# Closing transposes as accumulating identity products, and opening weight slabs and input in more DMAs

### What is the reference?

```python
def first_block(x, c, ...):
    c_act = jax.nn.silu(c)
    for l in range(DEPTH):                       # DEPTH = 2
        mod = c_act @ w_mod[l] + b_mod[l]
        sh1, sc1, g1, sh2, sc2, g2 = [m[:, None, :] for m in jnp.split(mod, 6, axis=-1)]
        h = _rms(x, ln1[l]) * (1 + sc1) + sh1
        x = x + g1 * _mixing(h, ...)
        h = _rms(x, ln2[l]) * (1 + sc2) + sh2
        x = x + g2 * _swiglu(h, ...)
    return x

def second_block(x, c, ...):
    cond = jax.nn.silu(c)
    for l in range(DEPTH):
        ...
        y = _hybrid_mixer(h, ...)
        x = x + g_m * _rmsnorm(y, norm_g[l, 1])
        h = _rmsnorm(x, norm_g[l, 2]) * (1.0 + sc_f) + sh_f
        y = _sq_relu_mlp(h, w_up[l], w_down[l])
        x = x + g_f * _rmsnorm(y, norm_g[l, 3])  # the last line of the last layer is the closing stage
    return x
```

### Which lines change?

The closing stage no longer adds y to `xT` on DVE. PE multiplies each 128 x 128 piece of `xT` with the identity into the eight output banks (`close_with_x`), and later multiplies the scaled y pieces with the identity into the same banks, where they add up. The x part of banks 0 to 3 stands before `post`, that of banks 4 to 7 behind it. Of the eight copies out, ACT takes banks 0, 2, 4, 6 and 7, DVE 1, 3 and 5.

In the opening, x comes in four DMAs of 512 KB, and the transposes run token tile by token tile. Slabs 2 and 3 of w_mod go to U[:, 8:24] right behind slabs 0 and 1, with no wait; the list of slabs has two fewer, and slab `qi` waits for `mg` 0 in place of `mg` 2, slab `v` for `mg` 1 in place of `mg` 3. DVE makes silu(c) and `cz` before it copies the banks.

```diff
+MOD_EARLY = 2
...
-LAST1.update({("mod", s): ("mg", s) for s in range(MOD_SLABS)})
+LAST1.update({("mod", s): ("mg", s) for s in range(MOD_SLABS) if not MOD_EARLY <= s < MOD_FIRST})
...
-    for _key in ([("mod", s) for s in range(MOD_FIRST)] if _l == 0 else []) + SLABS1:
+    for _key in ([("mod", s) for s in range(MOD_EARLY)] if _l == 0 else []) + SLABS1:
...
+EARLY_SLABS = [(1, 0, "mod", s) for s in range(MOD_EARLY, MOD_FIRST)]
...
+        def early_slab(j):
+            return U[:, 8 + 8 * j:16 + 8 * j, :].rearrange("p a b -> p (a b)")
...
-            sp.dma_start(U[:, 0:8, :].rearrange("p (t a) n -> p t (a n)", t=QT),
-                         A["x"][0].rearrange("(t p) d -> p t d", p=P)).then_inc(x_in, 16)
+            for i in range(QT):
+                sp.dma_start(U[:, 2 * i:2 * i + 2, :].rearrange("p a n -> p (a n)"),
+                             A["x"][0][P * i:P * i + P, :]).then_inc(x_in[i], 16)
...
-                if n == MOD_FIRST:
+                if n == RING - 1:
+                    for j in range(len(EARLY_SLABS)):
+                        sp.dma_start(early_slab(j), A["slabs"][len(ALL_SLABS) + j, :, 0:SLAB]).then_inc(early_in[j], 16)
+                if n == MOD_EARLY:
                     sp.dma_start(cst[:, 2 * P:C_MISC], A["consts"][:, 2 * P:C_MISC]).then_inc(tables_in, 16)
...
-            pe.wait_ge(x_in, 16)
-
-            for t in range(KT):
-                for i in range(QT):
+            for i in range(QT):
+                pe.wait_ge(x_in[i], 16)
+                for t in range(KT):
                     mm = pe.transpose(bank[t][:, P * i:P * i + P],
                                       U[:, 2 * i + t // 4, P * (t % 4):P * (t % 4) + P], ident)
-                mm.then_inc(full[t], 1)
+                    if i == QT - 1:
+                        mm.then_inc(full[t], 1)
...
+            def close_with_x(b):
+
+                half, i = b % 2, b // 2
+                pe.wait_ge(free[b], final[b])
+                for t in range(4):
+                    pe.matmul(bank[b][:, P * t:P * t + P], xT[:, 4 * half + t, P * i:P * i + P], ident, start=(t == 0),
+                              stop=False)
...
+                        if MOD_EARLY <= sl < MOD_FIRST:
+                            pe.wait_ge(early_in[sl - MOD_EARLY], 16)
+                            w8 = quarters(early_slab(sl - MOD_EARLY), KT)
...
+                        if (l, w) == (DEPTH - 1, 2):
+                            for b in MAIN:
+                                close_with_x(b)
                         pe.wait_ge(*s2["sa"].after(l, (KT - 1) * (w + 1) - (2 if w == 2 else 0)))
...
+            for b in SIDE:
+                close_with_x(b)
             for half in range(2):
                 for t in range(4):
                     pe.wait_ge(*x_ready(DEPTH - 1, 4 * half + t))
-                for i in range(QT):
-                    b = 2 * i + half
-                    pe.wait_ge(free[b], final[b])
-                    for t in range(4):
-                        mm = pe.transpose(bank[b][:, P * t:P * t + P], xT[:, 4 * half + t, P * i:P * i + P], ident)
-                    mm.then_inc(full[b], 1)
+                    for i in range(QT):
+                        b = 2 * i + half
+                        mm = pe.matmul(bank[b][:, P * t:P * t + P], y_tile(4 * half + t)[:, P * i:P * i + P], ident,
+                                       start=False, stop=(t == 3))
+                        if t == 3:
+                            mm.then_inc(full[b], 1)
...
-            for i in range(QT):
-                b = 2 * i
+            for b in (0, 2, 4, 6, 7):
                 act.wait_ge(full[b], final[b] + 1)
-                act.activation(U[:, b, :], bank[b][:, :], ACT.Copy).then_inc(out_ready[0], 1)
+                act.activation(U[:, b, :], bank[b][:, :], ACT.Copy).then_inc(out_ready[b % 2], 1)
...
-            for t in range(KT):
-                dve.wait_ge(full[t], 1)
-                dve.tensor_copy(xT[:, t, :], bank[t][:, :]).then_inc(free[t], 1)
 
             dve.wait_ge(c_exp, 1)
...
+            dve.wait_ge(cz_clear, 1)
+            dve.tensor_copy(cz[:, :, 0:1], c4[:, 0, :].unsqueeze(2)).then_inc(cz_ready, 1)
+            for t in range(KT):
+                dve.wait_ge(full[t], 1)
+                dve.tensor_copy(xT[:, t, :], bank[t][:, :]).then_inc(free[t], 1)
...
-            dve.wait_ge(cz_clear, 1)
-            dve.tensor_copy(cz[:, :, 0:1], c4[:, 0, :].unsqueeze(2)).then_inc(cz_ready, 1)
...
                             y = y_tile(n)
+                            if l == DEPTH - 1:
+                                dve.tensor_tensor(y, y, rb[:, 1, :], ALU.mult).then_inc(*s2["x"].up())
+                                continue
                             link(dve.tensor_tensor(y, y, rb[:, 1, :], ALU.mult))
                             dve.tensor_tensor(xT[:, n, :], xT[:, n, :], y, ALU.add).then_inc(*s2["x"].up())
-            for i in range(QT):
-                b = 2 * i + 1
+            for b in (1, 3, 5):
                 dve.wait_ge(full[b], final[b] + 1)
                 dve.tensor_copy(U[:, b, :], bank[b][:, :]).then_inc(out_ready[1], 1)
```

More of the change, by code:

```diff
@@ L828, in build @@
         mod_rest = sem("mod_rest")
-        x_in = sem("x_in")
+        x_in = [sem(f"x_in{i}") for i in range(QT)]
+        early_in = [sem(f"early_slab_in{j}") for j in range(MOD_FIRST - MOD_EARLY)]
         decays_in = [sem("decays_in0"), sem("decays_in1")]
@@ L1189, in _ @@
                         sl = st[1]
-                        pe.wait_ge(*sl1.ready(l, ("mod", sl)))
-                        w8 = ring[:, sl1.slot(l, ("mod", sl)), :].rearrange("p (k n) -> p k n", k=KT)
+                        if MOD_EARLY <= sl < MOD_FIRST:
+                            pe.wait_ge(early_in[sl - MOD_EARLY], 16)
+                            w8 = quarters(early_slab(sl - MOD_EARLY), KT)
+                        else:
+                            pe.wait_ge(*sl1.ready(l, ("mod", sl)))
+                            w8 = quarters(ring[:, sl1.slot(l, ("mod", sl)), :], KT)
                         for k in range(KT):
@@ L2755 @@
     inputs = {name: np.asarray(value) for name, value in inputs.items()}
-    slabs = np.zeros((len(ALL_SLABS), P, SLOT), np.float32)
-    for n, (blk, l, kind, s) in enumerate(ALL_SLABS):
+    slabs = np.zeros((len(ALL_SLABS) + len(EARLY_SLABS), P, SLOT), np.float32)
+    for n, (blk, l, kind, s) in enumerate(ALL_SLABS + EARLY_SLABS):
         slabs[n, :, 0:width(blk, kind, s)] = slab(inputs, blk, l, kind, s)
```

### What does the profiler show before the change?

The page is one execution under the profiler, slowest core; times in us unless marked ns, Lnnn a source line. Parts: engine busy times, 40 slices in busy tenths (PEclk is TensorE's granted clock), DMA queues, the critical chain, the costliest instruction groups (busy, mean ns, idle before and its releaser), DMA issues.

```text
span 3182.3 us, 33908 instructions
## 1 busy us (share of the span) xinstructions
PE 2959.4 (93%) x12242; PEld 2149.2 (68%) x12242; DVE 1802.7 (57%) x3815; ACT 763.6 (24%) x1793; POOL 937.9 (29%) x802
## 2 busy tenths in 40 slices
PE   7998999999899799999989998999998998899997
PEld 3444588888644468888864355788884445688886
DVE  1485459569438646956952734786924544551333
ACT  2244320000124442000022244210212235320111
POOL 0220124443313013444430401334440310244342
PEclk9998999999999899999999989999999998899998
DMA  5104124235311002434422201154431210122221
GB/s 222 73 27 185 56 106 170 106 134 182 105 53 54 27 27 93 159 109 148 173 95 68 74 27 67 64 198 162 164 114 49 58 57 27 53 80 102 84 80 53
DMA packets 41525, 309.10 MB, mean 97 GB/s; under 512 B 4608, under 2 KB 4736, under 8 KB 27152
## 3 DMA queue, kind: packets, MB, share of 16 engines
q1 hardware_dynamic: 39024, 302.68, 26.1%
q10 hardware_dynamic: 2304, 4.20, 0.5%
q0 software_dynamic: 32, 0.07, 0.0%
HBM read 300.63 MB, written 2.10 MB: 95 GB/s over the span
## 4 chain that ended last, share of the span: by engine, by line
PE 69%; DVE 18%; ACT 6%; issue 4%; DMA 3%; POOL 1%; DVEq 0%; SPq 0%; ACTq 0%; POOLq 0%
PE bank L1083 37%; PE bank L1063 9%; PE bank L1411 7%; PE bank L1137 3%; DVE nw L2035 3%; PE bank L1229 3%; DMA ring<-in_slabs 2%; DVE sel L2274 1%; DVE m L2273 1%; PE bank L1279 1%; DVE SPT L2338 1%; ACT SPT L1725 1%; PE bank L1266 1%; PE bank L1194 1%; DVE hT L2449 1%
## 5 line engine op out<-in xcount | busy, mean ns | idle before, releaser
L968 POOL TENSOR_TENSOR SPT<-ring 128x512 f32<-128x512 f32 (+2 forms) x140 | 175.1, 1251 | 960.4 <-DMA ring<-in_slabs 498.8
L1083 PE MATMUL bank<-U,ring 128*128 128x256 f32 x1728 | 410.5, 383 | 10.5 <-DVE U L2069 10.0
L1083 PEld LDWEIGHTS bank<-U,ring 128*128 128x128 f32 x1728 | 331.2, 192 | 58.4 <-DVE U L2069 11.6
L2035 DVE SCALAR_TENSOR_TENSOR nw<-sel,c,nw 128x256 f32<-128x256 f32 x504 | 326.0, 647 | 32.5 <-DMA sel<-in_mod_pieces 14.7
L1083 PE MATMUL bank<-U,SPT 128*128 128x256 f32 x1296 | 312.8, 380 | 5.5 <-POOL SPT L973 5.5
L1083 PEld LDWEIGHTS bank<-U,SPT 128*128 128x128 f32 x1296 | 246.9, 191 | 41.1 <-POOL SPT L973 7.4
L1083 PE MATMUL bank<-hT,SPT 128*128 128x256 f32 x1088 | 257.0, 379 | 0.0
L1411 PE MATMUL bank<-hT,ring 128*128 128x512 f32 x544 | 249.3, 606 | 6.8 <-ACT hT L1842 6.8
L2095 DVE TENSOR_TENSOR rb<-bank,nw 128x256 f32<-128x256 f32 x108 | 45.6, 422 | 357.5 <-PE bank L1083 259.7
L1229 PE MATMUL bank<-hT,ring 128*128 128x512 f32 x512 | 243.6, 619 | 4.7 <-ACT hT L1621 4.7
L1083 PE MATMUL bank<-hT,ring 128*128 128x256 f32 x1088 | 245.9, 379 | 0.0
(11 more groups left out here) (343 smaller groups left out, 4565.9 us busy)
## 6 DMA issues: line engine op xcount, KB each, us to landing
ring<-in_slabs SPq DMA_DIRECT2D x90, 2048.0 KB, 8.1
sel<-in_mod_pieces SPq DMA_DIRECT2D x144, 512.0 KB, 4.6
ring<-in_slabs SPq DMA_DIRECT2D x8, 1536.0 KB, 6.6
ring<-in_slabs SPq DMA_DIRECT2D x8, 1280.0 KB, 8.2
tmp<-nw ACTq DMA_DIRECT2D x16, 256.0 KB, 2.9
ring<-in_slabs SPq DMA_DIRECT2D x2, 1808.0 KB, 9.0
ring<-in_slabs SPq DMA_DIRECT2D x2, 1696.0 KB, 7.1
cst<-in_consts SPq DMA_DIRECT2D x1, 2112.0 KB, 14.8
```

The source lines that it names most:

```text
L968: pool.tensor_tensor(e1, a21, a22, ALU.add).then_inc(*pool_order.up())
L1083: mm = pe.matmul(into[j][:, c:c + HALF], lhs[:, k, :], rhs[:, k, :], start=(begin and k == 0), stop=(end and k == kp - 1))
L2035: ins = dve.scalar_tensor_tensor(a, w[:, k, :], c[:, j:j + 1], a, ALU.mult, ALU.add)
```

### How long did it take before?

| | |
|---|---|
| median of 3 timed runs | 3180.98 us (3180.53 to 3197.05) |
| profiled execution, own time | 3184.43 us |
| its span, first to last instruction | 3182.3 us |
| PE busy | 2959.4 us, 93% |
| DVE busy | 1802.7 us, 57% |
| ACT busy | 763.6 us, 24% |
| POOL busy | 937.9 us, 29% |
| mean granted clock of PE | 0.954 |
| moved by DMA | 309.10 MB, 97 GB/s on average |

### What was expected?

The opening was taken as bound by x, then PE and its slabs, the closing by DVE, then PE and copies. Gains 8.9 + 4.1 = 13.0 us gave 3171.4 profiled, less 3.45 for the median: 3168.0 us, range 3161.5 to 3177.

### Faster or slower?

The kernel now needs 0.63% less time.

| | before | after |
|---|---|---|
| first three timed runs, median | 3180.98 us | |
| timed runs beside each other, ten each, median | 3190.99 us | 3169.56 us |
| range of these | 3180.53 to 3197.67 | 3164.84 to 3182.36 |
| profiled execution, own time | 3184.43 us | 3180.96 us |
| its span | 3182.3 us | 3179.2 us |

The ratio after to before is 0.9937, with a 95% interval from 0.9919 to 0.9956: 20 us less, 14 to 26. The predicted time, 3168.0, is 1.6 us under the measured one. The predicted difference, 13.0 us, is not: it lies just outside the interval. The median of 3180.98, from which the sum was made, was that of only three executions (3180.53, 3180.98, 3197.05), two of them among the lowest of this kernel; ten gave 3190.99.

A forecast was written before the change was run, and what follows sets the result against it.

The forecast's parts named there:

- Opening: Start to first projection: x in pieces, early `cz` and slabs at once let `mg` 0 start at slab 0; gain 8.9 us.
- the middle course: Opening gain taken as 8.9 us, between 9.7 at full clock and 8.0 with `mg` 0 at half pace.
- the half pace price: Opening: `mg` 0 at half pace after PE's 3.2 us standstill, 3.64 us for 1.92, costs 1.7 us.
- just in time: Opening: slab 3 lands at 30.9 us, just as PE's chain, with `mp` 1 ending at 31.25, wants it.
- The rival of the named wait alone: Opening saves only the 4.4 us wait for slab 3, plus 4.1 in the closing: 3172.5 us; chance 0.12.
- Closing: After the last Strassen product: PE's identity products replace DVE's additions, PE becomes the bound; gain 4.1 us, range 0.4 to 4.5.
- 0.111 us an instruction: Closing: assumed PE time per identity-product instruction at clock 1.00, taken from L1469; bounds 0.108 and 0.226.
- The half pace rivals: Closing products at 0.226 us: from the end of `post`, 3179.1 us, chance 0.06; in all 128 instructions, 3185.4, chance 0.03.
- The rule weighed: Closing: the skill's rule that transposes don't count as PE-busy; if identity products were treated so, the half pace rival's sum.
- The step that failed: Between 50 and 3155 us the work stays as it is, so what the opening saves shifts everything behind it.
- step from the profiled execution to the median: Whole time: the median lies 3.45 us below the profiled execution, expected again: 3171.4 becomes 3168.0 us.
- "Faster by more than 0.5%": Whole time under 3165.1 us, a gain beyond the 16 us a measurement can tell from no change; chance 0.25.

The follow-up runs named there:

- e8: The change with half 1 of the closing back on DVE's additions and 16 transposes, half 0 still by products; 3170.32 us, ratio 0.9933, closing 16.1 us.
- e6: The change with the x products of banks 0 to 3 also placed behind `post`; 3171.99 us, ratio 0.9940, closing 22.1 us.
- e9: The change with the sum of squares (`ns`) ahead of `mg` 0 on PE; 3171.95 us, ratio 0.9941, projections at 37.20.

### Why was the prediction right, and where it was not?

**Opening.** Right in the path and, in part by luck, to the tenth: 8.9 predicted, 8.9 measured. x is still complete at about the same time, slab 0 landed at 15.90 (16.5 expected), `mg` 0 waited for it, no later slab was waited for, and PE's order took over. The clock cost more than the middle course allowed: PE idled from 12.3 to 16.0, then `mg` 0 took 2.85 us for 1.92 and the sum of squares 7.79 for 7.06. That is 1.7 us, the whole of the half pace price, where the forecast had counted 0.8. It was made good by slab 0, 0.6 us earlier than expected, and by 0.3 in what follows.

Slab 3 stood close behind as the next bound, as the forecast's "just in time" says. It landed at about 30.5 and was wanted at 32.3. Of the six profiles with this opening, `mg` 0 ran at full pace in one (e8, 1.92 us), and there PE did wait for slab 3; the projections came at 37.11, hardly earlier than in the others:

```profile
31.81 1.92 PE L1216 MATMUL bank<-U,cz 128*32 128x512 f32 x16 [0.91 <-DMA U<-in_slabs]
```

So a clock held at 1.00 ahead of the projections brings little here, since slab 3 is the bound then: 9.4 us by the start of the projections in e8, for 8.9 in after.

Undone one by one, the order of DVE is worth 2.9 us and the pieces of x 1.7; since several inputs bound `mg` 0 within a few us of each other, these need not add up, and what slabs 2 and 3 bring by themselves was not tried, nor what the opening would be with PE kept from pausing. The rival of the named wait alone, 4.4 us, is out: PE's whole chain moved.

**Closing.** Right: 4.1 predicted, 3.9 measured. 0.111 us an instruction, from a line that only resembles it, was 3.57 / 32 = 0.112 in `xT`'s first part, 3.72 / 32 = 0.116 in the second, and 6.49 / 58 = 0.112 in y's (the chain leaves PE at bank 5, some instructions before its end). PE took DVE's place as the bound, the clock stayed at 1.00 throughout, the output DMAs did not meet (4.62 us follow the last copy, as before). The half pace rivals did not come. e6 shows what the place of the products had to do with it: with PE's pause left open the clock fell, 1.8 us of the gain went with it, and 2.0 more with the hidden work. The kernel before paid for the clock here too, which the forecast does not name: its last 16 transposes took 3.62 us at 0.50, 0.226 us each for the 0.11 of an instruction of this size at 1.00, an estimated 1.8 us. A closing of before with the clock held was not tried.

**The rule weighed.** Transposes followed by a rise of the clock were in the trace of before. The products of the change, with 2.6 us of ones products among them, held 1.00 for 16.4 us. The Trainium skill, "TensorE: Matmul & The Clock Gate", Part 4: PE-mode transpose, says that a transpose "doesn't count as PE-busy the same way"; had products with the identity been treated so, the closing would have ended at half pace. The trace shows that they are not: the clock stayed at 1.00 through them. Whether a run of transposes as long would hold the clock was not tried.

**The step that failed** is the first one: that the change "leaves the work between 50 and 3155 us as it is", so that what the opening saves shifts everything behind it. The work it does leave; its time it does not. The middle was 5.9 us shorter by the mean, at a higher granted clock, and 18.8 or 20 stood in place of 13.0. Why the clock is higher there stays open. And the **step from the profiled execution to the median** took a sample of three for the kernel: their median, 3180.98, was 10.0 us under that of the ten runs beside the change (3190.99) and 11.5 under that of the 74 beside the experiments (3192.46). The medians of the first comparison differ by 21.4, which is 8.4 more than 13.0. The base was 10.0 too low and the gain 8.4 too small, and 3168.0 came out within 1.6 us of 3169.56 by luck. The range, 3161.5 to 3177, held; so did the forecast of a faster kernel. "Faster by more than 0.5%", to which the ratio of 0.9937 points (its interval reaches down to 0.44%), was given 0.25 only.

### What carries over to other kernels?

A second engine's additions can be handed to PE as accumulating identity products at two instructions per 128 x 128, but what it pays depends on how much of it lies in a pause of PE and on the clock. Here 3.6 of 14.2 us lay in the pause, and without that 0.1 of the 3.9 us was left: about half of the loss was work no longer hidden, the rest the clock that fell behind the open pause. In a chain that several inputs bound within a microsecond or two (slab 0, `cz`, the bank's copy, slab 3), undo each by itself before believing in one of them. And of a kernel whose executions scatter by 10 us, a forecast of 13 should be made and checked by the lengths of the stages and not by one profile's span or three runs; and how well a stage repeats is itself to be looked at, here to 0.1 us in the closing and to 0.6 or 1.9 us in the opening.

### What did the runs show that was not expected?

One stretch of 90 us, with PE busy for 82 to 85 of them, had a mean granted clock of 0.73, 0.88 or 0.94 in different executions of the same or nearly the same program, and the work at its end stands 10 us behind to 6 us ahead by it. A pause of PE stands before the place where the executions part, but it is the same in both. In after:

```profile
287.61 1.02 PE L1223 MATMUL bank<-cst,tab 128*128 128x1 f32 x8 [1.72 <-ACTq L1658]
```

and in e9:

```profile
286.52 1.02 PE L1223 MATMUL bank<-cst,tab 128*128 128x1 f32 x8 [1.72 <-ACTq L1658]
```

Some 2 us later the clock falls in both. In after it stays low for 17 us, in which PE does not pause at all; in e9 it is back after 3.4:

```profile
289.60:306.60 17.00, 17.00 (x69) 0.51 0.45 173
```
```profile
289.20:292.60 3.40, 3.40 (x18) 0.56 0.73 217
292.70:306.20 13.50, 12.44 (x80) 1.00 0.71 275
```

The same products stand behind the pause in both, and in neither did PE stop in the first 3.4 us of the low stretch. So this pause does not account for the difference; what does is not shown. The closing stage, by contrast, took 18.27 or 18.28 us in each of the eight profiles of kernels that have it as in the change.
